# Hymba decoder step on one core: projections and convolution of tiles 2 to 8 moved between the expert rows of tile 0

## The chip, the cores and the metric

The kernel runs on one core of one Trainium2 chip. The metric is the device time in microseconds of one execution, 3259.31 us before (median of three runs, 3256.96 to 3264.59). Everything is float32.

The engines are TensorE (PE: matmuls and transposes; PEld are its weight loads), VectorE (DVE), ScalarE (ACT), GpSimd (POOL, which issues the gathers) and SyncE (SP, which issues the other transfers). Each engine runs its own list of instructions in order and waits on semaphores.

## The reference

One layer of a hybrid decoder on 1024 prompt positions and 8 sample positions, width 1024:

```python
h = rmsnorm(x, norm_mix);  z = h @ w_in                # q (8 heads of 64), k, v (2 heads of 64), a, g (512 each)
q, k = rmsnorm(q, q_gain), rmsnorm(k, k_gain)          # per head
glu = a * sigmoid(g)
att = window attention of 128 keys, ALiBi, sinks       # blocks of 128 queries against 256 keys
cvo = silu(layernorm(depthwise_conv31(glu) + b))
x = x + concat(att, cvo) @ w_out
n = rmsnorm(x, norm_ffn);  s = (n @ w_pq) . sub_keys   # 8 heads, 2 halves, 128 scores each
# per position and head: top 16 of each half, top 16 of the 16x16 sums -> 16 experts of 16384, softmax gates
x = x + sum over 128 chosen experts e of gate_e * gelu(u_e . n) * v_e
x = x + (p @ w_ple_proj) * sigmoid(rmsnorm(x, norm_ple) @ w_ple_gate)
```

Each position reads its own 128 experts, a row of u and one of v, 8 KB together. That is 1 MB for 128 positions and one choice, and 1032 such gathers in all.

## The kernel before, in words

**Tiles and chunks.** The prompt is cut into 8 tiles of 128 positions; the 8 sample positions are a ninth, small one. For the projection, tiles 0 and 1 form chunk A (256 columns), tiles 2 to 5 chunk B (512), tiles 6, 7 and the sample chunk C (264). A group is one chunk times 128 columns of `w_in` (`z_group`, L1757 for most, L1749 and L1753 for the values): 14 groups per chunk, `a0` to `a3`, `g0` to `g3`, `q0` to `q3`, `k`, `v`. Groups go in turn to three PSUM banks; a bank is free when ScalarE or VectorE has taken its group. The weights of a group (512 KB) stand in five buffers, which POOL reloads (`load_w`, L695), once for A and once for B and C.

**Taking the groups.** Of an `a` and a `g` group `gate_sigmoid_z` (ScalarE) and `make_glu` (VectorE, L1232) make the convolution's input. A query or key group is squared (ScalarE), summed over heads (PE, L1768), rooted (ScalarE, L834), inverted (VectorE reciprocal, L1264) and scaled (`head_out`, L1271). The convolution is 31 taps for each of four channel groups, on VectorE (`conv_taps`, L1253): 256 columns wide for chunk A, 768 for B and C. LayerNorm and silu follow for each chunk (`conv_mean`, `conv_var`, `conv_squares`, `conv_scale`, `conv_affine`, `conv_silu`). Queries, keys, values and the convolution's output go to DRAM and come back tile by tile.

**The mix of a tile** (`mix_scores`, `mix_take`, `mix_max`, `mix_exp`, `mix_normalise`, `mix_turn`, `mix_values`, `mix_out`, `mix_add`) is attention, the product with `w_out` and the addition of x.

**The ranking of a tile** (`rank_norm`, `normalise`, `turn_h`, `query`, `key_scores`, `choose_lists`, `choose_pairs`, `name_experts`, `normalise_gates`) yields the indices and gates, in parts of one or two heads.

**The rows.** A gather (L786) brings choice j of a tile's positions into one of 7 ring slots. VectorE takes the dot with the normed x (`dot`, L1447). ScalarE makes gelu, gate and a diagonal matrix of the weights (`row_weight`, L983 to L993). Then PE adds diagonal times row into PSUM (`add_row`, L1951), or, for some of the rows, VectorE adds it (L1458); which rows these are `by_vector` says: every fourth in tiles 0 to 2, every fifth later. The next gather into that slot waits for this addition.

**The order.** It is written out by hand. First comes the prologue: all 42 groups, the mix of tile 0, the ranking of its first heads, and the convolution of all tiles. Then for tile t and choice j each engine runs the row's own step and whatever the tables put at that place: `START_AT` and `RANK_AT` the ranking, `MIX_AT` the mix of tiles 1 to 7 every 50 rows from row 0 on, `FIN_AT` the last step of the layer (`turn_x2`, `gate_product`, `ple_product`), from row 424 on. The ring's memory holds the weight buffers, the convolution and its scratch during the prologue. For this reason the fourth gather waits for all of that to be over:

```python
if turn == 3:
    pool.wait_ge(c_stored, 3 * CT * 16)
    pool.wait_ge(rms_used, len(RMS_USES))
    pool.wait_ge(nat_copied, 4)
```

The second half of the query weights (`wq_hi`, 4 MB) takes the memory of the transposed input, so it is loaded after the last group.

## Time and profile before

| | |
|---|---|
| median of three runs | 3259.31 us |
| profiled execution | 3260.41 us, its span 3258.7 us |
| PE / VectorE / ScalarE / POOL busy | 80% / 75% / 39% / 32% of the span |
| mean granted TensorE clock | 0.909 of full speed |
| bytes moved | 1167.5 MB, of which the gathers' queue 1104.3 MB |
| first gather, first row taken | 376.5 us, 419.7 us |
| tile 0 from its first row to the next tile | 372.7 us |
| tiles 1 to 6 | 367.6, 366.5, 343.1, 334.5, 329.9, 331.3 us |
| tile 7 with the sample's 8 rows | 366.8 us |
| behind it | 26.6 us |

A tile's time is from the copy of its normed x into PSUM (`place_h`, L978) to that of the next one; tile 0's is from its first dot. The idle time of an engine is shown in brackets ahead of a row, with what ended it.

### The profile page before, as it was taken

How to read it: one execution, taken by the hardware profiler on the slowest of the kernel's cores; microseconds unless marked ns; L12 is line 12 of the kernel's file. 1: busy time of each engine (PE TensorE's matmuls, PEld its weight loads, DVE VectorE, ACT ScalarE, POOL GpSimd, SP SyncE). 2: the span in 40 equal slices, each digit the busy share in tenths (PEclk: the TensorE clock that was granted, in tenths of full speed). 3: DMA queues.
4: the chain of work that ended last, by engine and by line, in shares of the span. 5: the costliest groups of instructions: out<-in, count | busy, mean ns of one | idle time of the engine just before them, and what ended most of it. 6: DMA issues, size and time to landing. Idle time of an engine off the chain costs nothing.

```text
span 3258.7 us, 27751 instructions
## 1 busy us (share of the span) xinstructions
PE 2593.5 (80%) x8072; PEld 1305.8 (40%) x8072; DVE 2457.1 (75%) x5089; ACT 1257.7 (39%) x3537; POOL 1044.5 (32%) x1117
## 2 busy tenths in 40 slices
PE   5789678878787877868688878886887787779978
PEld 5445443434344433433244324432443244424422
DVE  5667789697778878777678876887688768876654
ACT  3221243443444344334334344443443343334333
POOL 2000123333333333323333333333333333333342
PEclk9889879888898998988899989998999899989998
DMA  6311379998998999999999999999999999999996
GB/s 224 118 60 37 124 297 391 392 405 350 369 420 345 419 379 419 377 353 372 419 419 410 416 413 420 412 409 416 420 418 418 413 420 410 405 419 419 361 402 241
DMA packets 187759, 1167.50 MB, mean 358 GB/s; under 512 B 26919, under 2 KB 36855, under 8 KB 54478
## 3 DMA queue, kind: packets, MB, share of 16 engines
q0 software_dynamic: 154304, 1104.29, 83.6%
q1 hardware_dynamic: 33302, 61.43, 5.3%
q8 instruction: 64, 1.05, 0.1%
q14 instruction: 89, 0.73, 0.1%
HBM read 1147.41 MB, written 19.73 MB: 358 GB/s over the span
## 4 chain that ended last, share of the span: by engine, by line
PE 33%; DMA 29%; DVE 23%; ACT 8%; issue 6%; POOL 1%; SPq 1%; ACTq 0%; POOLq 0%; DVEq 0%
DMA ring<-in_peer_uv_dram,chosen 27%; PE VA L1951 18%; DVE ring L1447 6%; PE QB L1925 4%; DVE ring L1253 3%; DVE xf L1458 3%; PE VA L1757 2%; PE MB L2000 1%; ACT L983 1%; DVE top_i L1378 1%; ACT mix L870 1%; DVE ranks L1382 1%; ACT diag L993 1%; POOL ring L786 1%; PE MB L1840 1%
## 5 line engine op out<-in xcount | busy, mean ns | idle before, releaser
L1951 PE MATMUL VA<-ring,diag 128*128 128x512 f32 x3160 | 1661.1, 663 | 535.6 <-ACT diag L993 534.7
L1447 DVE CUSTOM_DVE_ANT_0 ring<-ring,HP 128x1024 f32<-128x1024 f32 x1024 | 1232.0, 1217 | 532.9 <-DMA ring<-in_peer_uv_dram,chosen 522.0
L786 POOL DMA_INDIRECT ring<-in_peer_uv_dram,chosen x1024 | 996.6, 973 | 1826.4 <-PE VA L1951 1027.0
L1951 PEld LDWEIGHTS VA<-ring,diag 128*128 128x128 f32 x3160 | 617.0, 207 | 1434.2 <-ACT diag L993 767.8
L983 ACT ACTIVATE dots<-dots 128x1 f32<-128x1 f32 x1024 | 205.7, 201 | 1342.7 <-DVE dots L1447 1330.7
L993 ACT ACTIVATE diag<-ident,dots 128x128 f32<-128x128 f32 x790 | 317.1, 401 | 73.7 <-ACT dots L986 1.1
L986 ACT ACTIVATE dots<-dots,gates 128x1 f32<-128x1 f32 x1024 | 301.5, 294 | 33.3
L1458 DVE SCALAR_TENSOR_TENSOR xf<-ring,dots,xf 128x1024 f32<-128x1024 f32 x234 | 299.6, 1280 | 15.5 <-ACT dots L986 13.2
L1253 DVE SCALAR_TENSOR_TENSOR ring<-ring,const_cols_sb 128x256 f32<-128x256 f32 (+1 forms) x232 | 156.0, 744 | 0.2
L1757 PE MATMUL VA<-wq_hi,ring 128*128 128x256 f32 (+2 forms) x416 | 137.9, 490 | 14.3 <-DVE xf L1271 8.1
L1925 PEld LDWEIGHTS QB<-hT,wq_lo 128*128 128x128 f32 x1024 | 126.5, 196 | 29.9 <-issue 29.9
L1925 PEld LDWEIGHTS QB<-hT,wq_hi 128*128 128x128 f32 x1024 | 125.8, 194 | 29.6 <-issue 29.6
L2000 PE MATMUL MB<-w_mix,mix 128*128 128x512 f32 x256 | 134.4, 617 | 3.0 <-DVE mix L1476 3.0
L1840 PE MATMUL MB<-w_mix,mix 128*128 128x512 f32 x256 | 131.6, 605 | 0.0
L1925 PE MATMUL QB<-hT,wq_lo 128*128 128x128 f32 x1024 | 126.6, 279 | 0.6 <-PE HP L1768 0.6
L1925 PE MATMUL QB<-hT,wq_hi 128*128 128x128 f32 x1024 | 125.8, 277 | 0.0
L1757 PEld LDWEIGHTS VA<-wq_hi,ring 128*128 128x128 f32 x416 | 85.0, 208 | 61.6 <-issue 37.4
L983 ACT ACT_TABLE_LOAD x67 | 86.0, 1283 | 1.2
L1447 DVE DVE_READ_ACCUMULATOR2_ANT dots<- 128x1 f32 x1024 | 83.9, 82 | 0.0
L1757 PE MATMUL HP<-wq_hi,ring 128*128 128x264 f32 (+2 forms) x208 | 66.5, 475 | 11.7 <-DVE xf L1271 11.1
L1840 PEld LDWEIGHTS MB<-w_mix,mix 128*128 128x128 f32 x256 | 49.6, 199 | 57.4 <-issue 57.3
L1378 DVE FIND_INDEX8 top_i<-top,ranks 128x8 uint32<-128x128 f32 x256 | 69.9, 285 | 0.0
(292 smaller groups left out, 1857.9 us busy)
## 6 DMA issues: line engine op xcount, KB each, us to landing
ring<-in_peer_uv_dram,chosen POOLq DMA_INDIRECT x1024, 10.3
ring<-in_w_in_blocks_dram POOLq DMA_DIRECT2D x28, 512.0 KB, 4.7
mix<-in_x_prompt_dram SPq DMA_DIRECT2D x12, 512.0 KB, 8.1
hq<-x SPq DMA_DIRECT2D x9, 512.0 KB, 7.9
wq_lo<-in_wq_heads_dram SPq DMA_DIRECT2D x4, 1024.0 KB, 29.5
x<-mix SPq DMA_DIRECT2D x8, 512.0 KB
wq_hi<-in_wq_heads_dram POOLq DMA_DIRECT2D x4, 1024.0 KB, 9.1
xf<-x SPq DMA_DIRECT2D x8, 512.0 KB, 11.6
```

Of the source, the lines that this page charges most:

```text
L786: nc.gpsimd.indirect_dma_start(rows[slot(turn)], None, peer_uv, bass.IndirectOffsetOnAxis(ap=index, axis=0)).then_inc(landed[slot(turn)], 16)
L983: steps.link(nc.scalar.activation(dot, dot, ACT.Gelu))
L986: nc.scalar.activation(dot, dot, ACT.Copy, scale=gates[:, t % 2, k:k + 1]).then_inc(weights_ready, 1)
L993: nc.scalar.activation(diag[:, n % DIAGS, :], ident[:, :], ACT.Copy, scale=dot).then_inc(diag_ready, 1)
L1253: ins = nc.vector.scalar_tensor_tensor(out=out, in0=src, scalar=w, in1=out, op0=ALU.mult, op1=ALU.add)
L1447: nc.vector.tensor_tensor_reduce(out=u_row(turn), in0=u_row(turn), in1=HP[:, :], scale=1.0, scalar=0.0, op0=ALU.mult, op1=ALU.add, accum_o ...
L1458: nc.vector.scalar_tensor_tensor(out=x, in0=v_row(turn), scalar=weight, in1=x, op0=ALU.mult, op1=ALU.add).then_inc(vd_used, 1)
L1757: last = nc.tensor.matmul(out[:, 0:width(chunk)], weights[:, k, :], hT_all[:, k, w], start=(k == 0), stop=(k == KD - 1))
L1840: ins = nc.tensor.matmul(MB[:, c * BANK:(c + 1) * BANK], mixedT[:, k, :], w_mix[:, k, c * BANK:(c + 1) * BANK], start=(i % KD == 0), stop= ...
L1925: last = nc.tensor.matmul(QB[:, at:at + P], wq(k, m), hT[:, k, :], start=(k == 0), stop=(k == KD - 1))
L1951: last = nc.tensor.matmul(VA[:, c:c + BANK], diag[:, n % DIAGS, :], v_row(turn)[:, c:c + BANK], start=v_turn(t, k) == 0, stop=v_turn(t, k) ...
L2000: last = nc.tensor.matmul(bank[0:R, c:c + BANK], x2T[:, k, 0:R], w_mix[:, k, c:c + BANK], start=(k == 0), stop=(k == KD - 1))
```

## The change

Only chunk A is projected and mixed ahead of the rows, with the groups `a0`, `g0`, `a1`, `g1` of B and C. The other 20 groups of B and C run between the rows of tile 0, one every second row from row 2 to row 46 (`Z_AT`; three of the 23 places are head sums). The 768-wide taps run one to a row from row 0 to row 109, after 14 in the prologue; the LayerNorms of B and C and the natural-order outputs run at rows 112 to 120.

- The groups in the rows use the two halves of MB in turn, so no mix runs in tile 0. Tiles 0 and 1 are both mixed in the prologue, from SBUF (`a_q`, `a_k`, `a_v`, `heads_of`, `first_out`), and their results stay in `xf`. Tiles 2 to 7 follow every 52 rows from row 132.
- Queries are no longer normalised where they are projected. `mix_square`, `mix_sums`, `mix_root` and `mix_scales` make a factor per query and head, which goes into the mask's slope, the maximum and the exponent's scale. The two gains are multiplied into the keys.
- The weight buffers (four), the convolution of B and C and its scratch move into the memory of `w_mix`. For tiles 0 and 1 `w_out` stands in ring slots 1 to 4, and it is loaded a second time, into `w_mix`, after the LayerNorms. The ring has 6 slots for the first 132 gathers, then 7.
- All weight loads and head stores move from POOL's queue to SP's. The first gather waits for the output product of tile 1.
- The ranking's parts of tile 0 are one, one, two, one, two and one heads, and the last five of them run in the rows. Of the query weights head 4 is loaded in the prologue, heads 5 to 7 after the last group.
- The ranking reads x from `xf` and no longer reloads it.
- VectorE adds every sixth row in tile 0 and every fifth later. The last step's places move back (`FIN_AT`).
- ScalarE no longer waits for the constants at its start, nor VectorE for the bias row's store.

The core of the diff:

```diff
 RING = 7
-WBUFS = 5
+FIRST_RING = 6
+SWITCH = 132
+WBUFS = 4
...
+LOOP_USES = ("Bk", "sBk", "Ck", "sCk", "Bv", "Cv", "Bq0", "Cq0", "Ba2", "Bg2", "Ca2", "Cg2", "Bq1", "Cq1", "Bq2", "Cq2",
+             "Bq3", "Cq3", "sSq", "Ba3", "Bg3", "Ca3", "Cg3", "mB", "vB", "mC", "vC")
...
-MIX_EVERY = 50
-MIX_AT = {m: (m - 1) * MIX_EVERY for m in range(1, NT + 1)}
-FIN_AT = {0: 424, 1: 474, 2: 524, 3: 574, 4: 650, 5: 778, 6: 906}
-RANK_LATE = {1: 25, 2: 14, 3: 4}
-
-START = ((0, 1), (1, 1), (2, 2), (4, 2), (6, 2))
+Z_AT = {use: 2 + 2 * i for i, use in enumerate(LOOP_USES[:23])}
+EARLY_TAPS = 14
+LN_AT = 112
+MIX_EVERY = 52
+MIX_AT = {m: 132 + (m - 2) * MIX_EVERY for m in range(2, NT + 1)}
+FIN_AT = {0: 512, 1: 562, 2: 612, 3: 662, 4: 712, 5: 778, 6: 906}
+RANK_LATE = {1: 30, 2: 28, 3: 14, 4: 2}
+
+START = ((0, 1), (1, 1), (2, 2), (4, 1), (5, 2), (7, 1))
...
-    return k == CHOICES - 1 or k % (4 if t < 3 else 5) == 0
+    return k == CHOICES - 1 or k % (6 if t == 0 else 5) == (1 if t == 0 else 0)
...
             def gather(turn, index):
                 if turn == 0:
-                    pool.wait_ge(c_stored, CT * 16)
-                if turn == 3:
-                    pool.wait_ge(c_stored, 3 * CT * 16)
-                    pool.wait_ge(rms_used, len(RMS_USES))
-                    pool.wait_ge(nat_copied, 4)
-                if turn >= RING:
-                    pool.wait_ge(*freed[turn - RING])
+                    pool.wait_ge(o_ready, 2)
+                    pool.wait_ge(first_kv_stored, 2 * 16)
+                if turn == SWITCH:
+                    pool.wait_ge(sig_used, len(SIG_USES))
+                    pool.wait_ge(sq_used, len(SQ_USES))
+                before = user_before(turn)
+                if before is not None:
+                    pool.wait_ge(*freed[before])
...
+            def mix_square(m):
+                if m < 2:
+                    act.wait_ge(zq_made, GROUP)
+                else:
+                    act.wait_ge(mqk_in, 32 * (m - 1))
+                    act.wait_ge(o_ready, m)
+                nc.scalar.activation(heads_of(m), queries_of(m), ACT.Square).then_inc(q_squared, 1)
...
+                    for use in LOOP_USES[:23]:                     # ScalarE; VectorE follows one row later
+                        if t == 0 and j == Z_AT[use] + 1:
+                            if use[0] == "s":
+                                root(use[1:], width(use[1]))
+                            elif use[1] == "g":
+                                gate_sigmoid_z(use[0], int(use[2]))
+                            elif use[1] == "q":
+                                take_q(use)
...
+                    if t == 0 and EARLY_TAPS + j < CT * TAPS:      # VectorE
+                        tap = EARLY_TAPS + j
+                        conv_taps(1, tap // TAPS, tap % TAPS, tap % TAPS + 1)
...
+                    for use in LOOP_USES[:23]:                     # PE
+                        if t == 0 and j == Z_AT[use]:
+                            if use[0] == "s":
+                                head_sums(use[1:])
+                            else:
+                                z_group(use)
...
+            sp.wait_ge(z_ready, len(GROUPS))                       # SP
+            for h in range(1, PH // 2):
+                sp.dma_start(wq_hi[:, h, :, :], wq_heads[PH // 2 + h]).then_inc(wq_hi_in, 16)
...
+            sp.wait_ge(c_stored, 2 * CT * 16)
+            for kv in range(KV):
+                sp.dma_start(w_mix[kv * HD:(kv + 1) * HD, 0:GROUP, :], ...).then_inc(wout_again, 16)
+            sp.dma_start(w_mix[:, GROUP:KD, :], w_out[QW:D, :].rearrange("(k p) n -> p k n", p=P)).then_inc(wout_again, 16)
...
+            sp.dma_start(new_v_prompt[0, 0].rearrange("w h d -> w (h d)"), v_dram[:, NT, :]).then_inc(outs_stored, 16)
+            sp.wait_ge(first_kv_stored, 2 * 16)
+            sp.wait_ge(outs_stored, 6 * 16)
+            load_qk(2)
+            load_v(2)
+            load_c(2)
```

## Rows read from the trace of the kernel before

**Rows 1.** Busy time by stretch: us, busy (x instructions) per engine, clock, DMA share, GB/s

```profile
28.30:116.00 87.70, 67.03 (x306) 56.32 (x306) 65.94 (x151) 31.28 (x50) 15.55 (x36) 0.88 0.60 196
...
137.50:376.50 239.00, 202.61 (x788) 127.36 (x786) 183.75 (x252) 45.51 (x84) 16.50 (x28) 0.91 0.17 53
...
419.70:500.00 80.30, 65.81 (x279) 40.29 (x279) 71.57 (x187) 34.36 (x100) 24.67 (x25) 0.83 0.88 335
500.00:792.40 292.40, 233.24 (x730) 117.58 (x729) 235.14 (x514) 118.78 (x356) 103.23 (x104) 0.90 0.96 384
792.40:1160.00 367.60, 301.21 (x954) 153.86 (x954) 298.31 (x649) 143.80 (x430) 122.12 (x129) 0.90 0.96 387
1160.00:1526.50 366.50, 284.59 (x944) 143.76 (x943) 286.39 (x627) 154.07 (x456) 124.22 (x129) 0.91 0.96 380
1526.50:1869.60 343.10, 279.79 (x805) 129.47 (x804) 264.48 (x582) 136.29 (x398) 122.67 (x128) 0.92 1.01 416
```

**Rows 2.** Timeline of the front: start, duration, engine, line, operation [idle before <-releaser]

```profile
43.39 0.43 DVE L1232 TENSOR_TENSOR ring<-VA,ring 128x256 f32<-128x256 f32 x1 [12.32 <-DMA bias_row<-ring]
...
376.46 1.02 POOL L786 DMA_INDIRECT ring<-in_peer_uv_dram,chosen  x1 [0.30 <-issue]
...
417.66 0.94 POOL L786 DMA_INDIRECT ring<-in_peer_uv_dram,chosen  x1 [37.66 <-DMA conv_cols<-ring]
...
419.69 1.22 DVE L1447 CUSTOM_DVE_ANT_0 ring<-ring,HP 128x1024 f32<-128x1024 f32 x1 [2.07 <-DMA out_dram<-s_v]
```

**Rows 3.** PE's groups, query lists (timeline) and rows of two choices (chain of waits)

```profile
130.39 7.03 PE L1757 MATMUL VA<-wq_hi,ring 128*128 128x512 f32 x16
...
174.92 3.72 PE L1757 MATMUL HP<-wq_hi,ring 128*128 128x264 f32 x16
...
336.87 7.38 PE L1925 MATMUL QB<-hT,wq_lo 128*128 128x128 f32 x64 [0.30 <-PE HP L1768]
...
2173.12 3.45 PE VA L1951 x8
```

**Rows 4.** VectorE: taps, dots, ranking, reciprocal (timeline); additions (groups, 420 to 800 us)

```profile
344.62 9.37 DVE L1253 SCALAR_TENSOR_TENSOR ring<-ring,const_cols_sb 128x768 f32<-128x768 f32 x10
...
453.56 1.21 DVE L1447 CUSTOM_DVE_ANT_0 ring<-ring,HP 128x1024 f32<-128x1024 f32 x1
...
454.70 1.21 DVE L1447 CUSTOM_DVE_ANT_0 ring<-ring,HP 128x1024 f32<-128x1024 f32 x1
...
371.53 0.28 DVE L1375 MAX8 top<-ranks 128x8 f32<-128x128 f32 x1
...
375.41 0.23 DVE L1397 CAST top_f<-top_i 128x16 f32<-128x16 uint32 x1
...
331.44 0.42 DVE L1405 TENSOR_TENSOR ranks<-top 128x256 f32<-128x256 f32 x1
...
334.40 0.23 DVE L1409 TENSOR_SCALAR gates<-best 128x16 f32<-128x16 f32 x1
...
338.59 0.17 DVE L1422 TENSOR_SCALAR part_i<-best_i 128x16 uint32<-128x16 uint32 x1
...
342.16 0.17 DVE L1429 SCALAR_TENSOR_TENSOR chosen<-first_key,second_key 128x16 uint32<-128x16 f32 x1
...
385.32 3.35 DVE L1282 RECIPROCAL ring<-ring 128x512 f32<-128x512 f32 x1 [6.88 <-ACT ring L834]
...
L1458 DVE SCALAR_TENSOR_TENSOR xf<-ring,dots,xf 128x1024 f32<-128x1024 f32 x33 | 42.3, 1280 | 4.9 <-ACT dots L986 3.1 <-DMA xf<-x 1.8
```

**Rows 5.** Transfers of the whole run: issue xcount, KB each, median us to landing

```profile
ring<-in_peer_uv_dram,chosen POOLq DMA_INDIRECT x1024, 10.3
...
w_mix<-in_w_ple_gate_dram SPq DMA_DIRECT2D x1, 4096.0 KB, 32.7
```

**Rows 6.** ScalarE's timeline at a table switch

```profile
52.19 1.28 ACT L808 ACT_TABLE_LOAD   x1
53.49 0.29 ACT L808 ACTIVATE stat<-stat,eps 128x1 f32<-128x1 f32 x1
```

More of the change, by code:

```diff
@@ L154, with slot, uses_before, user_before @@
 TURN, S_TURN = count_turns()
+def slot(turn):
+    return turn % FIRST_RING if turn < SWITCH else (turn - SWITCH + FIRST_RING) % RING
+def uses_before(turn):
+    return sum(slot(i) == slot(turn) for i in range(turn))
+def user_before(turn):
+    return max((i for i in range(max(0, turn - RING), turn) if slot(i) == slot(turn)), default=None)
 class Chain:
@@ L277, in hymba_step @@
         mx = mix[:, D:2 * D]
+        first_mx = mix[:, 3 * D:4 * D]
         natural = mix[:, 0:2 * KW + 2 * CONV]
-        x_junk = mix[:, 0:D]
+        at = carve(mix, 0)
+        acc = [at(768), at(768)]
+        qs = [at(BANK) for _ in range(QBUFS)]
+        x_junk = ranks[:, 0:D]
         at = carve(mix, 0)
@@ L1723, in _ @@
         def _(pe):
-            after = {}
             def transpose(out, src, rows_):
@@ L1756, in z_group @@
                     for k in range(KD):
-                        last = nc.tensor.matmul(out[:, 0:width(chunk)], weights[:, k, :], hT_all[:, k, w], start=(k == 0), stop=(k == KD - 1))
+                        last = nc.tensor.matmul(out[:, 0:width(chunk)], weights[:, k, :], hTc[:, k, :], start=(k == 0), stop=(k == KD - 1))
                 last.then_inc(z_ready, 1)
-            def wait_sum_bank():
-                if after:
-                    pe.wait_ge(after["sem"], after["count"])
             def head_sums(key):
@@ L1793, in conv_var, with mix_sums @@
                 pe.sem_inc(sq_used, 1)
-                after["sem"], after["count"] = rms_made, RMS_USES.index("L" + chunk) + 1
-            def mix_scores(m, g):
-                if g == 0:
-                    pe.wait_ge(mqk_in, 32 * (m + 1))
-                    if m == 1:
-                        pe.wait_ge(nat_copied, 4)
-                    elif m:
-                        pe.wait_ge(x1_ready, m)
+            def mix_sums(m):
+                pe.wait_ge(q_squared, m + 1)
+                if m == 1:
+                    pe.wait_ge(att_copied, 1)
+                elif m == 2:
+                    pe.wait_ge(nat_copied, 4)
+                elif m:
+                    pe.wait_ge(x1_ready, m)
+                for i in range(GROUP):
+                    last = nc.tensor.matmul(MB[:, BANK + i * KV:BANK + (i + 1) * KV], heads_of(m)[:, i, :], head_sel, start=True, stop=True)
+                last.then_inc(qsum_ready, 1)
+            def mix_scores(m, g):
+                if g == 0 and m < 2:
+                    pe.wait_ge(rms_used, RMS_USES.index("Ak") + 1)
+                    pe.wait_ge(zq_made, GROUP)
+                if g == 1:
+                    pe.wait_ge(q_rooted, m + 1)
                 if g >= 2:
@@ new lines, in _ @@
+            mix_scores(1, 0)
+            mix_scores(1, 1)
+            conv_mean("A")
+            z_group("Ba1")
+            mix_scores(1, 2)
+            mix_scores(1, 3)
+            conv_var("A")
+            z_group("Bg1")
+            for i in range(KD):
+                first_out(0, i)
+            mix_turn(1, 0)
+            mix_turn(1, 1)
+            mix_turn(1, 2)
+            mix_turn(1, 3)
+            mix_values(1)
+            for i in range(KD, 2 * KD):
+                first_out(0, i)
```

943 lines of the change are left out of this document (508 added, 435 removed).

## The prediction

> **What bounds the kernel now.** I read the stretch table first, then the timeline around the first expert rows, then PE's and VectorE's own rows, then the transfers.
>
> [rows 1] cuts the span where the work changes. Between 137.5 and 376.5 us the expert table is hardly read: the DMA share is 0.17, while TensorE is busy for 202.6 of 239 us. That stretch is projection and mixing. From row 0 on the picture turns: the tiles that do little else than rows run at a DMA share of 1.01 (tile 3: 343.1 us). Tiles 1 and 2, which also carry a mix every 50 rows and let VectorE add every fourth row, take 367 us at a share of 0.96: there the row chain, not the memory, sets some of the time. [rows 2] shows the front: the first gather goes out at 376.46 us, the fourth waits 37.7 us for the convolution's stores, and row 0 is taken at 419.69 us. So the kernel is 420 us without rows, 373 us of tile 0 (to 792.4), and seven more tiles with their tail. The change touches the first two numbers; the rest is nearly at what the memory gives.
>
> The sum is made against the profiled execution: span 3258.7 us, 3260.4 us with what lies around it, 1.1 us above the median of 3259.3 us.
>
> **The prologue: from 419.7 to about 265 us.** Removed: the wait of VectorE for the bias row's store (12.3 us of idle time in [rows 2]), ScalarE's wait for the constants, the normalising of chunk A's four query groups, and all DRAM round trips of tiles 0 and 1. Chunk A ended at 116 us with 67 us of PE work in 87.7 us [rows 1]; eight or nine microseconds earlier at the start and without the query norms I put its end at 95 us. Behind it stand on PE: four B groups of 7.03 us and four C groups of 3.72 us [rows 3] = 43; 32 output products of 2 instructions at 0.43 (3.45 us for 8 instructions, [rows 3]) = 28; four query lists, 7.4; two mixes, each 16 score instructions at 0.23, 16 transposes and 32 value products at 0.12 (the rates of [rows 3]), 9 and a little for sums: together 98 us. They don't run dense: each mix has a chain PE, VectorE, ScalarE, VectorE, PE, and the engines wait for each other in order. [rows 1] gives two ends for PE's share in such stretches: 0.85 (137.5 to 376.5) and 0.76 (28.3 to 116); two mixes in a row with fewer groups between them are worse than either, and I take 0.62: 158 us, to 253 us. The first gather waits for the second tile's output product, so it goes out there, and lands 10.3 us later [rows 5]: row 0 at about 265 us. Bounds: share 0.85 gives 220, share 0.5 gives 301. The SP queue now holds everything that POOL issued (weights, head stores) in one order; each weight load still has three groups of lead, against a wait of one group only when w_out's 4 MB stand ahead of it.
>
> **Tile 0: from 372.7 to about 505 us.** Two halves with different limits.
>
> Rows 0 to 46 carry 20 groups. PE: nine B groups of 6.9 and one of 7.4 (values), nine C groups of 3.6 and one of 5.7 = 107 us; 38 rows on PE, 4 instructions each, 1.73 us = 66; six query lists at 7.38/4 [rows 3] = 11; sums and scores 4. That is 188 us. VectorE over the same rows: 45 dots at 1.14 (distance of two starts in [rows 4]), 45 taps at 0.94, 8 row additions at 1.28, four heads of ranking at 10.6 (lists 4.1, pairs 3.1, names 3.6 by the first and last row of each), reciprocals and gating 11: about 157 us. So PE is the bound here. The groups are not preempted, and the taking of each by ScalarE stands ahead of the next row's weight, so each use leaves PE a gap. With the share that PE reached where it was the bound before (0.85) it is 221 us.
>
> Rows 47 to 127 carry no groups but 61 taps, two more ranking parts of three heads, two parts of tile 1 (four heads), and the two LayerNorms. VectorE: 81 dots 92, 13 additions 16, taps with their combining 60, seven heads 70 (a little less where two go together), LayerNorm reciprocals, subtractions and products 17: 255 less overlaps, I take 250. PE has 165 there. VectorE's best share with rows and ranking is 71.6/80.3 = 0.89 [rows 1]: 281 us. The heads 5 to 7 of the query weights come only after the last group, two rows before they are used: 3 MB beside gathers, some 10 us of PE, mostly inside VectorE's bound; 3 us. Together 505 us. Bounds: both halves dense gives 188 + 250 = 438; PE at 0.75 and VectorE at the 0.80 of tile 0 before gives 251 + 313 = 564. In return the removed normalising of the B and C queries (a 512-wide reciprocal is 3.35 us, [rows 4]) is already missing from these sums.
>
> Tile 0 thus ends at 265 + 505 = 770 us in place of 792.4: 22 us earlier, after a prologue 155 us shorter. That is the point of this case: what the prologue loses, tile 0 mostly gets back.
>
> **Tiles 1 to 7: about 15 us less.** In tiles 1 and 2 VectorE adds 27 rows and not 33: 12 additions of 1.28 [rows 4], 15 us. With that scheme tile 3 ran at a DMA share of 1.01 [rows 1]; if tiles 1 and 2 do as well, they lose up to 4% of 367 each, 30 us. Against that: 1.5 more mixes in these tiles (1.8 MB each, 4.3 us at 416 GB/s), a second load of w_out (4 MB, 10 us of bandwidth), and a heavier mix (a square, a root with its table loads, one scaling). The ranking no longer reloads x (seven times 0.5 MB, 9 us). I take -15; bounds -40 and +25.
>
> Sum: 3260.4 - 22 - 15 = 3223 us.
>
> **Two rules weighed.** A switch of ScalarE's table took 1.28 us and the next instruction started 0.02 us after it [rows 6]. The Trainium skill (ScalarE: Activation LUTs, What ACT_TABLE_LOAD costs) states 1283 ns plus a drain of 1380 ns for each switch; sigmoids, roots and affines in tile 0 add some 22 switches, so by the page the row chain would carry up to 58 us in place of 28. No drain shows in these rows, and the sum goes by the row. A 4 MB load beside gathers took 32.7 us to land [rows 5]. The Trainium skill (DMA: Bandwidth & Descriptors, Queues, rings and completion order) says that an engine takes turns between rings that have work, a packet each; by even turns, half of 416 GB/s, it would be an estimated 20 us, and the third rival below would vanish.
>
> **Rivals.**
> - *The groups serialise the row chain (slower).* Between rows 2 and 46 a row's weight waits on ScalarE for a group's end, then a table goes back, and only then PE has its next row. If each of the 23 uses exposes 3 us more than the share of 0.85 allows, tile 0 grows by 69 us: 3292 us. It decides from 37/23 = 1.6 us for each use. For it: ScalarE works in order, and PE was busy for only 0.80 of tile 0 from 500 us on [rows 1]. Against it: DIAGS and six ring slots let rows queue up.
> - *The engines overlap nearly fully (much faster).* Prologue 250, tile 0 at 445: row 128 at 695 us, 97 us earlier, with -15 behind: 3148 us. For it: VectorE's work itself shrinks: twelve query reciprocals are gone, four of them of 3.35 us [rows 4]. Against it: no stretch of before shows two engines above 0.9 at once.
> - *The second mix starts late.* Tile 2's inputs are issued behind the LayerNorm's stores, the copied outputs and the 4 MB reload; 32.7 us + 8 us of landing from row 121 on is 41 us, and row 132 comes 34 us later. ScalarE then blocks on the inputs for 7 us, and for 20 to 30 if the stores are slow: about 3250 us. This leaves hardly any gain.
>
> **How the numbers follow.** Forecast, 3185 to 3252 us: 0.42. Full overlap, below 3185: 0.20. Late mix or other small losses, 3252 to 3267: 0.13. Serialised groups, above 3267: 0.25. This kernel's measurement tells apart about 0.2%, 6.5 us: of the third case 0.03 counts as faster and 0.10 as the same. So faster 0.65, same 0.10, slower 0.25. The range reaches into both outer cases: 3150 to 3300 us, with about a tenth left out at each end; the forecast's own range is 3185 to 3252.
>
> **What would show it.** Row 0 taken between 240 and 290 us; the output products of tile 1 just ahead of the first gather; 4.7 us per row up to row 47 with PE busy for 0.85 and VectorE below 0.7, then 3.4 us per row with VectorE near 0.89; tile 0's end near 770 us; tiles 1 and 2 near 350 us at a DMA share of 1.0. Wrong would be: row 0 later than 300 us, more than 5.5 us per row in the first half, or ScalarE idle for tile 2's queries at row 132.

## The result, and the profile after

The changed kernel took 3288.5 us (median of 4 runs, 3281.2 to 3290.3) against 3258.1 us of the kernel before beside it: ratio 1.009, 95% interval 1.0063 to 1.0118. It is slower by some 30 us; 3223 us was forecast. Its profiled execution took 3287.8 us, with a span of 3286.1 us; the granted clock was 0.91 in both kernels.

I cut the span where place_h hands over from tile to tile (the first cut is 1.1 us ahead of row 0). The stretches of the changed kernel, columns as in [rows 1]: the prologue from 95 us on, tile 0 in three parts (up to row 47, rows 48 to 111, rows 112 to 127), then tiles 1, 2, 3 and 4:

```profile
95.00:236.00 141.00, 108.85 (x424) 68.48 (x424) 74.17 (x161) 44.03 (x83) 6.47 (x5) 0.88 0.17 59
236.40:456.00 219.60, 197.14 (x666) 111.56 (x666) 159.68 (x324) 73.85 (x184) 47.32 (x47) 0.96 0.72 260
456.00:670.00 214.00, 145.49 (x474) 76.67 (x474) 192.93 (x407) 70.56 (x208) 70.92 (x64) 0.89 0.83 321
670.00:755.00 85.00, 55.49 (x174) 28.41 (x172) 52.73 (x93) 43.28 (x91) 19.31 (x20) 0.86 0.75 246
755.00:1141.60 386.60, 298.67 (x977) 154.27 (x978) 285.04 (x615) 159.28 (x467) 121.66 (x125) 0.89 0.92 368
1141.60:1498.70 357.10, 296.06 (x973) 152.14 (x972) 288.70 (x656) 154.44 (x445) 123.05 (x129) 0.92 0.97 391
1498.70:1885.50 386.80, 297.07 (x934) 143.03 (x932) 282.01 (x640) 150.52 (x443) 124.12 (x129) 0.89 0.95 377
1885.50:2218.40 332.90, 278.16 (x822) 136.03 (x823) 263.74 (x569) 143.03 (x406) 123.42 (x128) 0.93 1.00 410
```

Against [rows 1]: tile 1 has grown by 19 us and tile 3 by 44; tile 3, which ran at a DMA share of 1.01, has dropped to 0.95. The last line is a tile with hardly anything but rows: 333 us.

The front, timelines of PE (the last output product of tile 1) and GpSimd (start, length, engine, line, operation; in brackets the idle time before and what ended it), answers to [rows 2]:

```profile
215.24 3.60 PE L1995 MATMUL MB<-ring 128*128 128x512 f32 x8
...
228.31 1.15 POOL L861 DMA_INDIRECT ring<-in_peer_uv_dram,chosen  x1 [215.28 <-DVE chosen L1573]
229.76 1.42 POOL L861 DMA_INDIRECT ring<-in_peer_uv_dram,chosen  x1 [0.30 <-issue]
```

The first gather leaves 148 us earlier than before and the next follows at once; row 0 is taken at 237.5 us.

| us | before | after | change |
|---|---|---|---|
| up to tile 0 | 415.9 | 236.4 | -179.5 |
| tile 0 | 376.5 | 518.6 | +142.1 |
| tiles 1, 2, 3 | 367.6, 366.5, 343.1 | 386.6, 357.1, 386.8 | +53.3 |
| tiles 4, 5, 6 | 334.5, 329.9, 331.3 | 332.9, 339.2, 328.0 | +4.4 |
| tile 7 and the tail | 393.4 | 400.5 | +7.1 |

The sum is +27.4 us. Tile 7 lay between 363 and 382 us in the runs below, whatever was changed, so its 7 us are not argued about. Tile 1, where a kernel left it as it is, lay between 378 and 387 us, tile 0 between 515 and 521.

For the rest I count rows by the starts of VectorE's dot (1024 in the span), and call a mix's cost the time of the rows from its first step to the next mix's, less the time of the same rows of a tile averaged over tiles 4 to 6 of the kernel before (331.9 us a tile). In the changed kernel mixes 2 to 7 cost 23, 13, 16, 15, 15 and 4 us, the sample's mix 31, and 11 more in the 52 rows behind it. In the kernel before: 6, 21, 10, 15, 12 and 8, and 20 and 14 (50 rows). Each kernel has one profile. In kernels that leave these places alone, mixes 3 to 7 together lie between 61 and 64 us, mix 2 between 16 and 23, rows 112 to 127 between 83 and 86, rows 128 to 143 between 54 and 61: a difference smaller than that shows nothing.

### The profile page after: what moved, and what is told of

The parts are those of the page before. It is cut to its first block, busy times and chain, and to the rows that moved or that the text cites. A ratio compares the mean times of both kernels' runs of the same rounds, so it can differ in the third digit from the quotient of the medians.

```text
span 3286.1 us, 28032 instructions
## 1 busy us (share of the span) xinstructions
PE 2621.1 (80%) x8206; PEld 1331.4 (41%) x8206; DVE 2404.4 (73%) x5082; ACT 1303.2 (40%) x3600; POOL 1023.0 (31%) x1077
## 4 chain that ended last, share of the span: by engine, by line
PE 40%; DMA 23%; DVE 21%; ACT 9%; issue 6%; SPq 1%; POOL 1%; ACTq 0%; DVEq 0%; POOLq 0%
PE VA L2123 21%; DMA ring<-in_peer_uv_dram,chosen 20%; DVE ring L1591 7%; PE QB L2097 4%; PE MB L1893 3%; DVE xf L1603 3%; DVE mix L1372 2%; PE VA L1893 2%; PE MB L2172 2%; ACT L1098 1%; ACT mix L983 1%; DVE top_i L1522 1%; DMA out_dram<-v_rows 1%; ACT diag L1108 1%; DVE ranks L1526 1%
## 5 line engine op out<-in xcount | busy, mean ns | idle before, releaser
L2123 PE MATMUL VA<-ring,diag 128*128 128x512 f32 x3252 | 1696.8, 659 | 579.0 <-ACT diag L1108 577.7
L2123 PEld LDWEIGHTS VA<-ring,diag 128*128 128x128 f32 x3252 | 633.6, 207 | 1490.0 <-ACT diag L1108 798.5
L1108 ACT ACTIVATE diag<-ident,dots 128x128 f32<-128x128 f32 x813 | 326.4, 402 | 79.2 <-PE VA L2123 3.7
L1603 DVE SCALAR_TENSOR_TENSOR xf<-ring,dots,xf 128x1024 f32<-128x1024 f32 x211 | 270.2, 1280 | 46.5 <-ACT dots L1101 45.6
L2097 PEld LDWEIGHTS QB<-hT,wq_hi 128*128 128x128 f32 x1024 | 133.9, 204 | 47.3 <-issue 47.3
L2172 PE MATMUL MB<-w_mix,mix 128*128 128x512 f32 x256 | 137.2, 630 | 3.0 <-DVE mix L1621 3.0
L1372 DVE SCALAR_TENSOR_TENSOR mix<-w_mix,const_cols_sb,mix 128x768 f32<-128x768 f32 x116 | 116.9, 1014 | 0.7
L1098 ACT ACT_TABLE_LOAD x82 | 105.2, 1283 | 1.4
L1893 PE MATMUL MB<-wq_hi,w_mix 128*128 128x512 f32 (+1 forms) x288 | 100.8, 505 | 2.4 <-DVE mix L1396 2.4
L2007 PE MATMUL MB<-w_mix,mix 128*128 128x512 f32 x192 | 97.8, 593 | 0.0
L1519 DVE MAX8 top<-ranks 128x8 f32<-128x128 f32 x256 | 62.8, 284 | 30.9 <-ACT ranks L1077 28.6
L1893 PEld LDWEIGHTS MB<-wq_hi,w_mix 128*128 128x128 f32 x288 | 57.4, 200 | 47.6 <-issue 39.4
```

What stands on the lines that cost most here:

```text
L1098: steps.link(nc.scalar.activation(dot, dot, ACT.Gelu))
L1108: nc.scalar.activation(diag[:, n % DIAGS, :], ident[:, :], ACT.Copy, scale=dot).then_inc(diag_ready, 1)
L1372: ins = nc.vector.scalar_tensor_tensor(out=out, in0=src, scalar=w, in1=out, op0=ALU.mult, op1=ALU.add)
L1603: nc.vector.scalar_tensor_tensor(out=x, in0=v_row(turn), scalar=weight, in1=x, op0=ALU.mult, op1=ALU.add).then_inc(vd_used, 1)
L1893: last = nc.tensor.matmul(out[:, 0:width(chunk)], weights[:, k, :], hTc[:, k, :], start=(k == 0), stop=(k == KD - 1))
L2097: last = nc.tensor.matmul(QB[:, at:at + P], wq(k, m), hT[:, k, :], start=(k == 0), stop=(k == KD - 1))
```

## Experiments

Theory B, formed on the table above: a mix costs the row chain a price of its own, several times that of its bytes, and the change carries some of that price out of tile 0. Rivals: the second mix starts late behind the reload of w_out (A); the mixes stand too close; the sample's columns come late; fifth rows (VectorE adding every fifth row in place of every fourth) hurt; something that the new prologue leaves behind.

**Mix 2's inputs ahead of the reload.** ScalarE's wait in tile 1 of the changed kernel (engine, line waited for: total, times, longest):

```profile
ACT mix L953 <- DMA mix<-k_cols: 8.1, 1, 8.1
```

```diff
+            sp.wait_ge(first_kv_stored, 2 * 16)
+            load_qk(2)
+            load_v(2)
...
+            load_c(2)
...
-            load_qk(2)
-            load_v(2)
-            load_c(2)
```

> The changed kernel took 3288.5 us, tiles 1 to 7 took 65 us more than in the kernel before. Here the three loads of mix 2 (its q, k and v, and the copy of the last v rows to the output) leave SP's queue ahead of the 4 MB reload of w_out, and its conv columns right after their store. Theory A (the loads of mix 2 come late: the copy in front of them took 36.05 us behind the reload, and ScalarE then waited 8.1 us for the columns): tile 1 falls from 386.6 us to 365 to 372 us, the whole to 3265 to 3275 us. Theory B (any mix beside the rows costs some 15 to 20 us of row time, wherever it stands, and 1.5 of them moved out of tile 0): tile 1 falls by the 8 us of that wait at most, the whole stays above 3278 us.

Ratio 1.0075 (1.0049 to 1.0100). The wait is gone, but tile 1 is 382.3 us, inside the 378 to 387 of kernels that leave it alone: A explains a few us at most, and even these aren't resolved.

**Mixes further apart.**

```diff
-MIX_EVERY = 52
+MIX_EVERY = 70
-FIN_AT = {0: 512, 1: 562, 2: 612, 3: 662, 4: 712, 5: 778, 6: 906}
+FIN_AT = {0: 610, 1: 658, 2: 706, 3: 754, 4: 802, 5: 854, 6: 906}
```

> Mixes every 70 rows in place of 52, and the stores of finished tiles later to fit. Theory A (a loaded stretch: mixes close together saturate the DMA engines, whose share was 0.92 to 0.97 in tiles 1 to 3): the sum of tiles 1 to 6 falls by 20 us or more, the whole to about 3265 us. Theory B (each mix has its own price of some 15 to 20 us through waits in order on the engines): tiles 1 to 3 lose about 1.5 mixes, some 25 us, tiles 4 to 6 gain as much; the whole stays within 8 us of 3288.5.

Ratio 1.0073 (1.0051 to 1.0095). Tiles 1 to 4 took 359.9, 351.2, 368.1 and 369.4 us: 15 less together (up to 7 of it can be the scatter of mix 2), with what tiles 1 to 3 lost mostly found again in tile 4, where the sample now stood. B, with at most a small part for the density.

**Sample steps later.**

```diff
+LAG = 8
-                    if g == MIX_AT[SAMPLE] + 4:
+                    if g == MIX_AT[SAMPLE] + LAG + 4:        # all later steps alike; FIN_AT of tiles 0 to 4 is 8 rows later too
```

> The steps of the sampled rows' mix that use the state columns stand 8 rows later; their loads stay where they are. In the changed kernel ScalarE waits 19.0 us for those columns in tile 3 and VectorE 12.1 us behind it. If that wait is what tile 3 lost (386.8 against 343.1 us before): tile 3 falls to 370 to 375 us and the whole by 12 to 18 us, to about 3273 us. If the wait only hid another limit (the DMA share was 0.95 there): tile 3 stays above 380 us and the whole above 3282 us.

Ratio 1.0083 (1.0058 to 1.0108). Tile 3 fell to 376.8 us, 10 less, and the sample's rows from 31 to 25; ScalarE still waited 17.3 us for the state columns. Neither expectation held: eight rows of lead didn't outrun the transfer.

**Fourth rows, in the changed kernel and out of it.**

```diff
-    return k == CHOICES - 1 or k % (6 if t == 0 else 5) == (1 if t == 0 else 0)
+    return k == CHOICES - 1 or k % (6 if t == 0 else 4 if t < 3 else 5) == (1 if t == 0 else 0)
```

> In tiles 1 and 2 VectorE takes every fourth sum of a row again, as before, not every fifth. The prediction put this part of the change at 30 us less. If that holds: tiles 1 and 2 together grow from 743.7 us by 15 to 30 us, the whole to 3303 to 3318 us. If the rows beside the mixes are bounded by the DMA engines or by TensorE: no change within 6 us, or a gain of up to 15 us because TensorE does less.

Ratio 1.0090 (1.0066 to 1.0114). Tiles 1 and 2, columns as in the stretch table:

```profile
756.60:1130.00 373.40, 295.77 (x954) 153.64 (x955) 292.48 (x623) 157.55 (x460) 119.37 (x126) 0.88 0.95 381
1130.00:1489.60 359.60, 294.77 (x960) 151.78 (x959) 295.69 (x659) 152.52 (x438) 124.83 (x130) 0.91 0.96 389
```

Together that is not 15 to 30 us more, but 11 less than in the changed kernel, and 3 less than the lowest sum among kernels that leave both tiles alone (736.1). The same part alone, put into the kernel before:

```diff
-    return k == CHOICES - 1 or k % (4 if t < 3 else 5) == 0
+    return k == CHOICES - 1 or k % (4 if t < 1 else 5) == 0
```

> The kernel before with VectorE taking every fifth sum in tiles 1 and 2 in place of every fourth: this part of the change alone. The prediction had up to 30 us less from it: 3228 us. The fourth rows put back into the changed kernel gave 11 us less in tiles 1 and 2, so by that it gives nothing or costs: 3255 to 3272 us.

Ratio 1.0009 (0.9992 to 1.0025). Tiles 1 and 2 in that kernel:

```profile
783.10:1148.70 365.60, 304.67 (x976) 155.17 (x975) 291.18 (x643) 146.98 (x436) 122.80 (x128) 0.92 0.97 392
1148.70:1517.60 368.90, 295.79 (x970) 150.11 (x969) 279.38 (x622) 157.67 (x463) 126.05 (x128) 0.91 0.95 374
```

They sum to 734.5 us against 734.1 before, and the whole agrees within some 8 us. The 30 us that the prediction took from fifth rows do not exist.

**The mixes late, in the kernel before.** Prologue and tile 0's own work stay as they were; only the places move, those of the last step of the layer and of the ranking too.

```diff
-MIX_AT = {m: (m - 1) * MIX_EVERY for m in range(1, NT + 1)}
-FIN_AT = {0: 424, 1: 474, 2: 524, 3: 574, 4: 650, 5: 778, 6: 906}
-RANK_LATE = {1: 25, 2: 14, 3: 4}
+MIX_AT = {m: 132 + (m - 2) * 52 if m > 1 else 0 for m in range(1, NT + 1)}
+FIN_AT = {0: 512, 1: 562, 2: 612, 3: 662, 4: 712, 5: 778, 6: 906}
+RANK_LATE = {1: 25, 2: 28, 3: 14, 4: 2}
```

> The kernel before with its prologue and tile 0 as they are, but mixes 2 to 7 and the sampled rows from row 132 on, every 52 rows, and the finishing of tiles at the rows of the changed kernel (and the ranking of tiles 2 to 4 later to fit). If what tiles 1 to 7 lose is the price of the mixes that left tile 0: tile 0 falls from 377 to 345 to 355 us, tiles 1 to 7 grow by 30 to 60 us, and the whole is at 3260 to 3290 us. If it is something that the change of the prologue left behind (the reload of w_out, the ring, the sixth sums): tiles 1 to 7 stay within 10 us of the kernel before and the whole falls to 3235 us.

Ratio 1.0009 (0.9992 to 1.0026). Tiles 0 to 3:

```profile
413.40:758.70 345.30, 264.14 (x840) 133.52 (x841) 291.58 (x674) 138.43 (x413) 123.95 (x129) 0.90 0.98 396
758.70:1120.30 361.60, 286.42 (x935) 146.78 (x934) 286.43 (x598) 149.85 (x451) 125.17 (x127) 0.90 0.95 387
1120.30:1474.80 354.50, 287.21 (x948) 148.53 (x947) 293.80 (x652) 143.86 (x431) 126.74 (x131) 0.94 0.98 397
1474.80:1861.50 386.70, 298.41 (x909) 141.57 (x907) 280.58 (x636) 146.77 (x438) 122.56 (x128) 0.88 0.95 377
```

Tile 0 is 31.2 us shorter, tiles 1 to 6 are 31.1 us longer. Tile 3 is that of the changed kernel to 0.1 us (386.7 and 386.8), so all its 44 us come with the moved mixes, not with the prologue. This is the experiment that settles the largest part: of the 57.7 us that tiles 1 to 6 lost, 31 are the price of work that left tile 0. Of the remaining 27, 25 stand in tile 1 (386.6 against 361.6). The kernel with the fourth rows put back divides them: it has fourth rows in tiles 1 and 2 as this one has, and its two tiles took 733.0 us against 716.1. That is 17 us more, and its rows 128 to 143 alone took 17 more (60.5 against 43.5). So outside these rows the changed kernel's heavier mixes cost nothing that shows in tiles 1 and 2; the other 10 us are what fifth rows cost here, 3 to 11 with the scatter.

**What those 17 us are: the LayerNorms and the reload.** Rows 112 to 127 took 84 us and rows 128 to 143 took 61 in the changed kernel, where 16 free rows take about 41. First the LayerNorm steps alone, begun at row 110 and set over 16 rows:

```diff
-LN_AT = 112
+LN_AT = 110
-                    if t == 0 and j == LN_AT + 1:
+                    if t == 0 and j == LN_AT + 2:
                         conv_squares("B")
...
-                    if t == 0 and j == LN_AT + 8:
+                    if t == 0 and j == LN_AT + 16:
                         take_natural()
```

> Of the changed kernel only the steps of the two LayerNorms at the end of tile 0 are moved: begun at row 110 and spread over 16 rows, in place of rows 112 to 120. In the changed kernel rows 112 to 127 took 84 us, about 44 more than 16 rows without such steps. If the steps cost because each engine waits for the other in the same row: rows 96 to 127 fall from 131 to about 105 us, tile 0 from 517 to 490 to 500, the whole to 3255 to 3265 us. If the work itself bounds (ScalarE's table loads, VectorE's reciprocals): the same time only spreads, tile 0 stays above 510 us.

Ratio 1.0079 (1.0053 to 1.0105). Tile 0 fell by 19 us to 499.7, as the theory of waits had it, and tile 1 rose by 18 to 404.9: rows 128 to 143 now took 75 us. Both tiles, and two waits of tile 1:

```profile
235.40:735.10 499.70, 390.70 (x1293) 213.46 (x1294) 404.92 (x822) 187.53 (x482) 131.07 (x126) 0.91 0.78 288
735.10:1140.00 404.90, 306.41 (x997) 158.14 (x996) 285.45 (x615) 159.16 (x467) 125.20 (x130) 0.88 0.92 360
```

```profile
POOL ring L861 <- PE VA L2123: 202.6, 80, 21.1
ACT mix L953 <- DMA mix<-k_cols: 20.4, 1, 20.4
```

Row 128 came 15 us earlier (742.9 us against 757.6), but the loads of mix 2 left SyncE's queue 4 us later (770.3 against 765.9), behind the later stores. So ScalarE's wait grew from 8.1 to 20.4 us. Theory A, worth a few us at most in the changed kernel, took back at least 12 of the 19 us here. Then the reload's bytes, an eighth of w_out:

```diff
-            sp.dma_start(w_mix[:, GROUP:KD, :], w_out[QW:D, :]...)
+            sp.dma_start(w_mix[:, GROUP:KD, 0:P], w_out[QW:D, 0:P]...)      # the kv parts alike
```

> The changed kernel with the reload of w_out at the end of tile 0 cut to 128 of its 1024 columns (0.5 of 4 MB; the mixes of tiles 2 and on are then computed with rests of other data, so the output is not the reference's), w_mix cleared at the start. Rows 128 to 143 took 61 us in the changed kernel and 39 in the kernel before, 43 with the late mixes in the kernel before. If the reload's bytes make that (the prediction put them at 10 us): tile 1 falls from 383 to 371 to 375 us. If its place in the queue ahead of mix 2's inputs makes it (8.1 us of waiting on ScalarE) too: to 360 to 368 us. If neither: no change.

Ratio 1.0038 (1.0018 to 1.0058). Tile 1:

```profile
759.70:1137.70 378.00, 298.67 (x977) 153.97 (x978) 284.85 (x614) 159.28 (x466) 122.82 (x126) 0.90 0.93 371
```

That is 8.6 us less, at the lower edge of tile 1's scatter and above both expected ranges. Rows 112 to 127 fell from 84 to 76 us, which is clear of theirs; rows 128 to 143 took 53, hardly below their 54 to 61. Tiles 0 and 1 together took 888.9 us, against 898.4 to 905.3 in kernels that leave both alone: the 4 MB, with ScalarE's wait that went with them, cost 10 to 16 us, where 10 were priced. Rows 128 to 143 still take 10 us more than the 43 of the kernel with late mixes, and no run shows why.

How the reload and the gathers share the engines stands in the queues' packets, MB and share of time from 735 to 760 us of the changed kernel (q0 the gathers, q1 the reload):

```profile
q0 software_dynamic: 702, 5.23, 59.0%
q1 hardware_dynamic: 859, 3.39, 42.5%
```

The reload got 136 GB/s and the gathers 209, about half of their 416.

**What a mix's price consists of.** Three kernels cut one kind of work each out of mixes 3 to 7, which cost 63 us together (61 to 64 where they are left alone). The later tiles then compute with other numbers and choose other experts, but tiles 4 to 6 took 997 to 1001 us together in all three, against 1000: the choice doesn't change the rows' time. The transfers:

```diff
-                sp.dma_start(mq, q_dram[m]).then_inc(mqk_in, 16)
+                n = P if m == 2 else P // 8
+                sp.dma_start(mq[:, :, 0:n], q_dram[m][:, :, 0:n]).then_inc(mqk_in, 16)     # k, v, conv columns, x alike
```

> Mixes 3 to 7 load an eighth of their q, k, v, conv columns and x (some 1.1 of 1.28 MB are left out, so the output of those tiles is not the reference's); every step stays. A mix cost 13 us of row time in the changed kernel over a tile without mixes (mixes 3 to 7: 13.4, 15.6, 15.2, 14.5, 4.4 us, 63 together). Theory by bytes, as the prediction priced it (1.1 MB at 416 GB/s is 2.7 us for each): five mixes fall by 13 us, tiles 1 to 3 from 1130 to about 1117 us. Theory by bytes alone (the whole price is transfer): they fall by 50 us. Theory by waits in order: no change within 5 us.

Ratio 1.0068 (1.0046 to 1.0090); mixes 3 to 7 cost 67 us, not 13 or 50 less. SyncE's queue in tile 2 (packets, MB, share of the 16 engines), first the changed kernel, then this one:

```profile
q1 hardware_dynamic: 2297, 5.37, 3.8%
```

```profile
q1 hardware_dynamic: 4216, 2.51, 2.2%
```

The engines' time for the transfers fell, by 1.6% of 357 us, and the rows didn't notice. The number of packets rose, so only bytes and engine time are ruled out, not the packets. Then the elementwise work:

```diff
+                    w = WIN if m < 3 else WIN // 8
-                    last = nc.vector.scalar_tensor_tensor(out=probs[:, h, :], ...
+                    last = nc.vector.scalar_tensor_tensor(out=probs[:, h, 0:w], ...   # maximum, exponentials, normalising alike
```

> The changed kernel; in mixes 3 to 7 VectorE's score sums, maximum and normalising and ScalarE's exponentials cover 32 of 256 columns (so those tiles' attention is not the reference's); all steps, loads and products stay. A mix's VectorE work falls from 10 to about 4 us, its ScalarE work by 3 us. Mixes 3 to 7 cost 63 us of row time in the changed kernel. If VectorE's work is the price: they cost 25 to 40 us, tiles 1 to 3 fall by 25 to 35. If waits in order or PE are: the fall is under 10 us.

Ratio 1.0009 (0.9991 to 1.0027); mixes 3 to 7 cost 42 us, 21 less. Tiles 1 to 3 took 1101 us in place of 1130:

```profile
756.70:1125.30 368.60, 295.99 (x977) 153.09 (x978) 274.13 (x615) 156.39 (x467) 119.82 (x125) 0.91 0.96 385
1125.30:1474.40 349.10, 293.99 (x964) 151.20 (x963) 278.01 (x656) 152.04 (x444) 122.70 (x128) 0.93 0.99 401
1474.40:1858.10 383.70, 297.36 (x941) 143.38 (x939) 277.10 (x640) 149.59 (x443) 125.61 (x129) 0.90 0.95 380
```

The tiles fell by 29 us, as the expectation had it for VectorE's work as the price, but 7 of these are mix 2, which was left alone; the mixes' cost stayed just above its 25 to 40 us. A third of the price is this work, VectorE's and ScalarE's together. And PE's products:

```diff
+                w = BANK if m < 3 else BANK // 8
-                ins = nc.tensor.matmul(MB[:, c * BANK:(c + 1) * BANK], mixedT[:, k, :], w_mix[:, k, c * BANK:(c + 1) * BANK],
+                ins = nc.tensor.matmul(MB[:, c * BANK:c * BANK + w], mixedT[:, k, :], w_mix[:, k, c * BANK:c * BANK + w],   # scores, values alike
```

> The changed kernel; in mixes 3 to 7 PE's scores cover 32 of 256 columns, the values' products 32 of 128, the output products 64 of 512 (so those tiles' output is not the reference's); all instructions and steps stay. A mix's PE work falls from 28 to about 13 us. If PE's products are the price: mixes 3 to 7 cost 25 to 40 us in place of 63. If VectorE's work or the waits are: the fall is under 10 us.

Ratio 1.0052 (1.0033 to 1.0071); mixes 3 to 7 cost 54 us, 9 less (tile 2 took 353.3 us):

```profile
1140.50:1493.80 353.30, 272.28 (x962) 145.10 (x961) 289.46 (x656) 154.73 (x445) 121.81 (x128) 0.89 0.97 396
```

PE's busy time fell by 24 us in that tile, its length by 4. With the shorter elementwise work VectorE's busy time had fallen by 11 us and ScalarE's by 2 in the same tile, and its length by 8. The three cuts together leave half of the 63 us unexplained; the waits in order between a mix's steps are the candidate, tried with more room below. The rows of mix 5 in the changed kernel (1227.6 to 1378.1 us; busy, mean ns, idle before) show what was cut:

```profile
L2007 PE MATMUL MB<-w_mix,mix 128*128 128x512 f32 x32 | 16.4, 593 | 0.0
L1957 PE MATMUL MB<-mix 64*128 64x256 f32 x16 | 4.0, 389 | 0.0
L1441 DVE SCALAR_TENSOR_TENSOR mix<-dist,stat,MB 128x256 f32<-128x256 f32 x8 | 3.4, 476 | 1.9 <-PE MB L1957 1.9
L1457 DVE TENSOR_TENSOR mix<-mix,stat 128x2048 f32<-128x2048 f32 x1 | 2.3, 2293 | 0.0
L1447 DVE TENSOR_REDUCE stat<-mix 128x8 f32<-128x2048 f32 x1 | 2.3, 2286 | 0.0
```

The few elementwise instructions cost more than PE's many. I put this down to their place: VectorE's dot stands at the head of every row, and the sums, the maximum and the normalising hold it for 1.7 to 2.3 us at a time. That is argued from the code, not shown; nor was VectorE's part parted from that of ScalarE's exponentials.

**The sample's columns.** SyncE's timeline in tile 3 of the changed kernel, and the wait that follows:

```profile
1667.13 24.39 SPq L759 DMA_DIRECT2D mix<-in_state_cols_dram  x4
```

```profile
ACT mix L998 <- DMA mix<-in_state_cols_dram: 19.0, 1, 19.0
DVE mix L1469 <- ACT mix L998: 12.1, 1, 12.1
```

Four transfers of 120 KB in pieces of 120 bytes hold SyncE for 24.4 us. Most of that is not the pieces' own time. SyncE had issued the sample's keys just before, 512 KB in pieces of 512 bytes, and from 1672 to 1688 us its queue still carried these, as many packets as the gathers moved, though these had 14 times the bytes. In all of the 24.4 us the engines moved 383 GB/s; 98 to 130 they moved only behind it, from 1691 to 1703 us. The 120-byte pieces moved from 1688.7 to 1693.4 us, when the gathers had run dry (none was issued from 1677.6 to 1699.6 us). The queues in the first stretch (packets, MB, share of the 16 engines), and SyncE's in the second:

```profile
q0 software_dynamic: 844, 6.13, 93.4%
q1 hardware_dynamic: 846, 0.43, 9.5%
```

```profile
q1 hardware_dynamic: 4278, 0.53, 76.2%
```

The Trainium skill (DMA: Bandwidth & Descriptors, Specifications) says that pieces under 512 bytes don't reach line rate. The second stretch agrees: 0.53 MB in 76% of 4.7 us is 148 GB/s, against 410 at a share of 1.00 in tile 4.

```diff
-                        for c in range(CT):
-                            sp.dma_start(s_hist[:, c, :, 0:HIST], state_cols[:, c, :, :]).then_inc(sm_in, 16)
+                        sp.dma_start(s_state, state_cols).then_inc(sm_in, 16)
...
+                        nc.vector.tensor_copy(out=s_hist[:, :, :, 0:HIST], in_=s_state).then_inc(s_zeroed, 1)
```

> In the changed kernel the state columns of the sampled rows (480 KB) are loaded by one transfer into a dense buffer and copied to their place by VectorE, in place of four transfers in pieces of 120 bytes; the steps behind it stand 4 rows later. There the four transfers took 14.6 us to land, ScalarE waited 19.0 us for them, and the DMA engines moved 78 to 161 GB/s in that stretch. If the small pieces are the price of the sampled rows' mix (31 us in rows 444 to 495 and 11 behind them): tile 3 falls from 387 to 355 to 365 us, the whole to 3258 to 3268 us. If the price is in the steps: tile 3 stays above 378 us.

The state columns now also stand ahead of the keys in the queue, and the load of the cached values waits for the convolution. Ratio 1.0042 (1.0022 to 1.0062). Issue 0.33 us, landing 7.8; the sample's rows cost 17 us in place of 31, tile 3 took 373.1 us. Half of the expected gain, and the 11 us behind the sample's rows stay. How much of the 14 us is the pieces' size, the place ahead of the keys or the four rows of lead is not parted: eight rows of lead alone gave 6.

```profile
1674.41 0.33 SPq L759 DMA_DIRECT2D mix<-in_state_cols_dram  x1
```

**All repairs.** Early loads, LayerNorms spread, mixes every 60 rows, sample steps 18 rows later, and in tile 0 VectorE adds every third row up to row 47, where PE is the bound, and none behind it:

> The changed kernel with five repairs together: loads of mix 2 ahead of the reload, LayerNorm steps spread, the sampled rows' steps 18 rows behind their loads, mixes every 60 rows, and in tile 0 VectorE taking every third sum up to row 47 and none behind it. If the losses of tiles 0 to 3 are waits in order that room removes: tile 0 at 485 us, tiles 1 to 7 at 2470 us, the whole at 3225 to 3240 us, below the kernel before. If they are the price of the work in any order: 3265 to 3280 us.

Ratio 0.9965 (0.9944 to 0.9985), 3243.3 us: tile 0 at 479.2 us, tiles 1 to 7 at 2491. It is below the kernel before, but just above the range of the first expectation. The repairs took 39 us off tile 0 (12 of them in rows 0 to 47, 18 in rows 112 to 127) and 14 off the sample's rows; mixes 2 to 7 still cost 93 us, so their price stayed. With the dense load, and a lag of 6 rows:

> The five repairs together (0.9965 of the kernel before) with the dense load of the state columns, the sampled rows' steps 6 rows behind their loads in place of 18. If the small pieces are the price: tiles 3 and 4 fall from 714 to 690 us and the whole to 3215 to 3225 us. If not: 3235 to 3245 us, as without it.

Ratio 0.9908 (0.9875 to 0.9941), 3230.3 us, between the two expectations: tiles 3 and 4 at 697.5 us, the sample's rows at 5 us in place of 16. And with room between the steps of a mix:

```diff
-                        if g == MIX_AT[m] + 9:
+                        if g == MIX_AT[m] + 12:
                             mix_exp(m)
...
-                        if g == MIX_AT[m] + 17:
+                        if g == MIX_AT[m] + 27:
                             take_att(m)
```

> As the kernel with all repairs and the dense load, but the steps of each mix stand further apart (the scores taken two rows behind their products in place of one, the exponentials 12 rows in and not 9, the turned rows taken two rows behind the turning, the values' sums three rows behind it; a mix every 64 rows in place of 60). Theory by waits: a mix cost 12 to 15 us because an engine waits in order for the one before it in the next row; with room it costs 5 to 8, and tiles 1 to 4 fall by 25 to 40 us. Theory by work: the row chain loses what the mix's instructions take on VectorE, ScalarE and PE; then the mixes cost the same and tiles 1 to 4 stay within 8 us.

Ratio 0.9873 (0.9835 to 0.9911), 3216.0 us: this version beats both kernels, by 1.3% and 2.2%. Over the one ahead of it the gain is 14 us, and the two intervals overlap. In the profiles tiles 1 to 4 fell by 15 us, between the two expectations: mixes 2 to 7 from 86 to 64 us, the sample's rows up from 5 to 15. That speaks for waits between a mix's steps as a part of its price, some 20 of 86 us, but mixes every 64 rows and other places of the loads came with it. Tiles 0 to 3 of it:

```profile
237.50:716.90 479.40, 389.29 (x1315) 212.29 (x1316) 398.83 (x817) 189.52 (x487) 131.20 (x126) 0.93 0.81 301
716.90:1083.70 366.80, 283.15 (x851) 137.21 (x850) 265.64 (x571) 149.02 (x437) 126.04 (x131) 0.92 0.98 393
1083.70:1439.40 355.70, 292.52 (x1018) 157.24 (x1017) 296.96 (x680) 157.66 (x449) 127.79 (x128) 0.93 0.97 390
1439.40:1787.20 347.80, 288.17 (x947) 150.25 (x946) 278.11 (x606) 152.78 (x444) 125.14 (x129) 0.93 0.98 398
```

## Why the prediction was wrong

- **Prologue, 265 us forecast, 237.5 measured.** Right in kind, inside its bounds, if just ahead of the 240 to 290 us that it named as its sign. The share of PE was the mis-sized term: 0.62 was taken because two mixes in a row should be worse than what [rows 1] showed; it was 108.9 of 141 us, 0.77, near chunk A's 0.76 before. The first gather went out 9.5 us behind tile 1's last output product, because it waited for VectorE's choice of experts (215.24 to 218.84 us, 228.31 us and its bracket in the rows above), a wait that the sum did not have.
- **Tile 0, 505 us forecast, 518.6 measured.** The first half was right: 219.6 us against 221, PE-bound, at a share of 0.90 against 0.85 with 9 us more work on PE. In the second half 281 us became 299, more than all of it in rows 112 to 127 (85 us), whose LayerNorms were counted as VectorE's time and not as a chain of waits; spreading them took 19 us off, and 8 of the 85 are the reload.
- **Together** tile 0 ended at 755.0 us, 37 earlier than before; 22 were forecast. This half of the prediction gave 15 us more than it promised.
- **The step that failed: "Tiles 1 to 7: about 15 us less."** It was 65 more. Its first term, "they lose up to 4% of 367 each, 30 us", was read from a DMA share of 1.01 in tile 3 [rows 1]; but that tile had no mixes 2 to 7 to carry, and that, not its fifth rows, was why it ran at 1.01. Fifth rows alone change nothing (734.5 against 734.1 us). Its second term, "1.5 more mixes in these tiles (1.8 MB each, 4.3 us at 416 GB/s)", priced by bytes what the row chain pays for in engine time and order: moving the mixes costs tiles 1 to 6 31.1 us in place of 6.5, and cutting their bytes gives nothing back. Of what a mix costs, a third is shown to be elementwise work and a seventh PE's products; for the other half only the gain from more room speaks for order. The reload was 10 to 16 us, not 10, and 8 of these stand in tile 0. Of the 27 us left over, 3 to 11 are what fifth rows cost in this kernel, though they do nothing in the kernel before, and 17 stand in rows 128 to 143; the reload and the wait for mix 2's inputs can be up to 8 of these 17, the rest is open.
- **What stood in the rows.** The sign was in [rows 1]: tiles 1 and 2 took 367 us, tile 3, with only the end of the sample's mix, 343. Tile 4, with neither, took 334.5: 33 us for two and a half mixes, 13 each. The prediction gave 15 us of this to fourth rows in each tile and priced the mixes by bytes, and so had little left for them. Its tile 0 had been built from parts without mixes, so their price left the sum there and came back nowhere.
- **Rivals.** Serialised groups: wrong in place, the groups' rows ran as forecast, though the total came near its 3292 us. Full overlap: no. The late second mix happened (8.1 us, at the low end of the 7 to 30 named), but explains a few us of the total at most.
- **The two rules weighed.** The Trainium skill's drain behind a table load (ScalarE: Activation LUTs, What ACT_TABLE_LOAD costs) shows no more here than before: 82 loads on the row's line took 1283 ns each, and the instruction behind the one at 237.78 us started at 239.07 us. The Trainium skill's turns between rings, a packet each (DMA: Bandwidth & Descriptors, Queues, rings and completion order), agree with the 844 packets beside 846 in tile 3, though the profile does not show how many go in one turn. But the estimate of half the bandwidth for the reload took the packets to be of one size: its packets carried some 4 KB on average and the gathers' 7.5 (735 to 760 us), it got 136 GB/s, its last 2 MB took 34.4 us to land, and the wait came.

## What to carry to other kernels

Work moved out of a stretch keeps its price; look for that price in the profile as the difference between tiles that carry it and tiles that don't, and don't replace it by bytes. Where two differences coincide (a mix and fourth rows here), a difference between tiles can't be given to either: undo one of them first. In a row chain with a ring of a few rows, a stall that empties the ring is not made up behind it, since free tiles already run at a DMA share of 1.0 (tile 4 of the changed kernel); so try to set each step some rows behind what it waits for. Read a queue by its packets as well as its bytes, and see what was issued ahead of a transfer before its wait is put down to the transfer itself.

## What the runs showed of the hardware

- Beside gathers SyncE's queue moved as many 512-byte packets as they moved of their own (846 and 844 from 1672 to 1688 us of the changed kernel), which gave it 27 GB/s, and the reload of w_out, in larger packets (859 beside 702 from 735 to 760 us), got 136. The 120-byte pieces came at three for two (2682 beside 1753 from 1772 to 1804 us in the kernel with all repairs).
- The four transfers of 120-byte pieces held SyncE's queue for 24.4 us in the changed kernel, where the gathers ran dry meanwhile, and for 58.2 us in the kernel with all repairs, where they went on (412 GB/s); as one dense transfer ahead of the keys they took 0.33 us to issue and 7.8 to land.
- Cutting an inner dimension to an eighth did not shorten the queue's list: 4216 packets in place of 2297 for less than half the bytes, at 2.2% in place of 3.8% of the engines' time.
